# Hybrid decoder layer on eight cores: instructions of the opening stage placed in another order on SyncE, GpSimd, ScalarE and VectorE

**Trace summary.** One profiled execution on the slowest core, in us unless ns is written; L12 is line 12 of the kernel. 1 busy time (PEld: TensorE's weight loads), 2 busy tenths in 40 slices (PEclk: granted clock), 3 DMA queues, 4 the chain that ended last, 5 costly groups with the idle time before them and its releaser, 6 DMA issues.

```text
span 595.1 us, 11186 instructions; the slowest of 8 cores (589.1 to 595.2 us)
## 1 busy us (share of the span) xinstructions
PE 560.6 (94%) x4164; PEld 531.2 (89%) x4164; DVE 394.7 (66%) x676; ACT 316.1 (53%) x594; POOL 296.7 (50%) x319
## 2 busy tenths in 40 slices
PE   5997899699999999999999999999999999999995
PEld 4997788598989979899998878989999999999994
DVE  3979726768476679856767886766667676664442
ACT  5584456354353555565454764545766766454330
POOL 5634147534141427547354567573987988600000
PEclk7998899799999999999999997998999999999997
DMA  8669563416152442415022323663776746035601
GB/s 240 194 203 251 151 212 99 123 54 148 49 115 98 94 121 71 111 51 120 6 59 50 144 72 106 206 196 95 255 236 222 248 163 229 39 97 196 191 5 72
DMA packets 34741, 80.20 MB, mean 135 GB/s; under 512 B 6528, under 2 KB 15104, under 8 KB 34560
## 3 DMA queue, kind: packets, MB, share of 16 engines
q1 hardware_dynamic: 34688, 79.49, 45.0%
HBM read 68.45 MB, written 1.05 MB: 117 GB/s over the span
## 4 chain that ended last, share of the span: by engine, by line
PE 60%; issue 9%; DMA 8%; POOL 7%; DVE 6%; ACT 5%; SPq 4%; POOLq 0%; DVEq 0%; ACTq 0%
PE proj L212 8%; PE proj L214 8%; PE proj L213 8%; PE turned L212 6%; PE turned L213 6%; PE turned L214 6%; DMA k_t<-k_tmp 4%; SPq L637 3%; PE z L212 3%; PE z L214 3%; PE z L213 3%; DMA x_tok<-in_x_tokens 3%; POOL gate L830 2%; PE z L1849 2%; POOL k_tmp L806 2%
## 5 line engine op out<-in xcount | busy, mean ns | idle before, releaser
L212 PE MATMUL proj<-x_hi,wk_hi 128*128 128x256 f32 x256 | 75.1, 294 | 4.4 <-DVE wk_lo L1308 3.4
L958 POOL TENSOR_TENSOR up_lo<-up_raw,up_hi 128x1024 fp32r<-128x1024 f32 x28 | 68.2, 2447 | 20.6 <-ACT up_hi L1223 20.4
L213 PE MATMUL proj<-x_lo,wk_hi 128*128 128x256 f32 x256 | 73.0, 285 | 0.0
L214 PE MATMUL proj<-x_hi,wk_lo 128*128 128x256 f32 x256 | 72.9, 285 | 0.0
L824 POOL COPY carry<-keep 128x2 f32<-128x2 f32 (+1 forms) x56 | 10.4, 186 | 108.8 <-DVE keep L1385 54.4
L212 PE MATMUL proj<-wv_hi,x_hi 128*128 128x512 f32 x128 | 53.4, 417 | 2.2 <-DVE wv_lo L1308 2.2
L212 PEld LDWEIGHTS proj<-x_hi,wk_hi 128*128 128x128 f32 x256 | 49.5, 193 | 5.3 <-DVE wk_lo L1308 3.7
L214 PE MATMUL proj<-wv_hi,x_lo 128*128 128x512 f32 x128 | 50.8, 397 | 0.0
L213 PE MATMUL proj<-wv_lo,x_hi 128*128 128x512 f32 x128 | 50.7, 396 | 0.0
L780 POOL TENSOR_TENSOR x_lo<-x_raw,x_hi 128x512 fp32r<-128x512 f32 x30 | 38.6, 1292 | 23.0 <-ACT x_hi L1010 23.0
L213 PEld LDWEIGHTS proj<-x_lo,wk_hi 128*128 128x128 f32 x256 | 49.6, 194 | 0.0
(11 more groups left out here) (314 smaller groups left out, 1930.3 us busy)
## 6 DMA issues: line engine op xcount, KB each, us to landing
up_raw<-in_w_up SPq DMA_DIRECT2D x30, 512.0 KB, 4.8
wd_raw<-in_w_down SPq DMA_DIRECT2D x16, 704.0 KB, 6.1
w_raw<-in_w_first SPq DMA_DIRECT2D x17, 512.0 KB, 7.3
k_t<-k_tmp SPq DMA_DIRECT2D x64, 128.0 KB, 2.4
x_raw<-in_x_tiles SPq DMA_DIRECT2D x28, 256.0 KB, 3.0
x_tok<-in_x_tokens SPq DMA_DIRECT2D x14, 512.0 KB, 3.8
up_raw_more<-in_w_up SPq DMA_DIRECT2D x14, 512.0 KB, 4.4
wo_raw<-in_w_o SPq DMA_DIRECT2D x8, 512.0 KB, 4.0
```

Source lines behind the costliest of these rows:

```text
L212: pe.matmul(out, sh, mh, start=first and i == 0, stop=False)
L213: pe.matmul(out, sh, ml, start=False, stop=False)
L214: mm = pe.matmul(out, sl, mh, start=False, stop=last and i == n - 1)
L958: pool.tensor_tensor(m["up_lo"][:, i % 4], up_raw(i).rearrange("p (k f) -> p k f", k=KD), m["up_hi"][:, i % 4].bitcast(F32), ALU.subtract) ...
```

**Timings so far.**

| what | value |
|---|---|
| time, median of 3 runs | 597.33 us (597.17 to 598.8) |
| the profiled execution's own time | 597.11 us |
| its span on the slowest core (core 5) | 595.2 us |
| spans of the 8 cores | 589.1 to 595.2 us |
| PE busy | 560.6 us, 94% of the span |
| PE weight loads busy | 531.2 us, 89% |
| DVE busy | 394.7 us, 66% |
| ACT busy | 316.1 us, 53% |
| POOL busy | 296.7 us, 50% |
| DMA | 80.20 MB, mean 135 GB/s, 255 GB/s in the fullest slice |

**Computes.**

```python
h = rmsnorm(x, norm1_g)
proj = h @ w_in                                 # columns: a_in | q | k | v | p_in
y_a = chunked_sgu(a_in, ...)                    # gelu, RMSNorm of v, causal 128-chunks
y_b = stick_breaking_attention(q, k, v)         # 8 heads of 64, all 2048 keys
y_c = causal_pool_mixer(p_in, ...)              # trailing means over 2, 4, 8, 16 tokens
x = x + rmsnorm_per_head([y_a, y_b, y_c]) @ w_o
x = x + conv_gated_ffn(rmsnorm(x, norm2_g), w_up, conv_w, conv_b, w_down)
return rmsnorm(x, final_g)

# causal_pool_mixer, per group g with window w
d = (csum - shifted csum) / min(pos + 1, w) - p
y = d @ pool_w[g]                               # then times pool_scale
```

**Modification.** Six edits, all of them of order.

1. SP: the four loads of tile 6's x are issued ahead of that tile's first token load and of the moves of K jobs 0 and 1.
2. POOL: all seven additions of `add_windows` are done in one run ahead of the loop, after `bring_carry(1)`; `subtract_token` is done in step 2, and was in step 3. The ranges of steps 0 to 2 go, and with them a wait.
3. ACT: the wait for the gain vector `g1` stands behind the first `high_x` and was ahead of it.
4. ACT: V's weight chunks 2 and 3 come ahead of `keep_rms(NT - 1)`, chunks 4 to 7 between and behind the two `high_k`, and all of them ahead of `square_tokens(NT - 2, 0)`.
5. DVE: `low_w(W_K + 7)`, the last of K's eight low parts, comes ahead of `spread_rms(NT - 1)`.
6. DVE: the four copies into `comb` come behind `mean_rms(X_PREV)`; they stood ahead of the `q_halo` copies.

```diff
@@ sync
             load_w(W_V + 4)
             load_w(W_V + 6)
+            for q in range(XQ):
+                load_x(NT - 2, q)
             load_tokens(NT - 2, 0)
             move_k(0)
             move_k(1)
-            for q in range(XQ):
-                load_x(NT - 2, q)
             load_tokens(NT - 2, 1)
@@ gpsimd
             bring_carry(0)
             bring_carry(1)
+            pool.wait_ge(xlo_done, XQ * (place_of(NT - 2) + 1))
+            add_windows(range(len(window_steps)))
 
             for n in range(NU + AV_LAG):
...
-                if n == 0:
-                    add_windows(range(0, 3))
                 if n == 2:
-                    pool.wait_ge(pow_done, place_of(NT - 3) + 1)
-                    add_windows(range(5, 7))
-                if n == 3:
                     subtract_token()
-                if n == 1:
-                    add_windows(range(3, 5))
@@ scalar
-            act.wait_ge(g_loaded, 16)
             for q in range(XQ):
                 high_x(X_OWN, q)
+                if q == 0:
+                    act.wait_ge(g_loaded, 16)
                 high_w(2 * q)
...
             high_w(W_V)
             high_w(W_V + 1)
+            high_w(W_V + 2)
+            high_w(W_V + 3)
             keep_rms(NT - 1)
+            high_w(W_V + 4)
+            high_k(0)
+            high_w(W_V + 5)
+            high_k(1)
+            high_w(W_V + 6)
+            high_w(W_V + 7)
             square_tokens(NT - 2, 0)
-            high_k(0)
-            high_w(W_V + 2)
-            high_k(1)
-            for w in range(W_V + 3, W_END):
-                high_w(w)
             for q in range(XQ):
                 high_x(NT - 2, q)
@@ vector
             low_w(W_K + 6)
+            low_w(W_K + 7)
             spread_rms(NT - 1)
-            low_w(W_K + 7)
-            dve.wait_ge(const_ready, 5)
-            dve.wait_ge(const_zero, 3)
-            for half in range(2):
-                rs = slice(half * HD, (half + 1) * HD)
-                for e in range(2):
-
-                    dve.tensor_copy(m["comb"][rs, e, e * HD:(e + 1) * HD], ident[rs, rs]).then_inc(comb_ready, 1)
             dve.wait_ge(q_halo_zero, 1)
...
             mean_rms(X_PREV)
+            dve.wait_ge(const_ready, 5)
+            dve.wait_ge(const_zero, 3)
+            for half in range(2):
+                rs = slice(half * HD, (half + 1) * HD)
+                for e in range(2):
+
+                    dve.tensor_copy(m["comb"][rs, e, e * HD:(e + 1) * HD], ident[rs, rs]).then_inc(comb_ready, 1)
             take("v", 1)
```

**After the run.** New time over old: 0.9906, so faster.

The changed kernel takes 592.8 us in the median of its runs, against 597.33; the ratio of the two is 0.9906 (0.9881 to 0.993). It was measured twice more, on two other chips, at 0.9870 (0.9846 to 0.9893) and 0.9896 (0.9860 to 0.9933). The mean of the three, 0.9891, is 6.5 us. The forecast was 587.5, 9.8 us less than before. Of the five runs of each kernel one was slow (609.44 us, with four cores at a lower granted clock, and 635.43 us); the other four have medians of 591.8 and 597.33, and the ratio goes by these. The sign came as told. The 591.8 lies above the likeliest case's 585.5 to 590 and near the upper end of the whole range of 582.5 to 592.5; the 592.8 lies just outside it.

The account below looks back on a forecast made before the run. PE was taken as the bound, nine tenths busy or more nearly everywhere, with gaps in the first 120 us. Terms 0.3 + 4.0 + 1.4 + 3.7 + 1.4 = 10.8 of 597.1 gave 586.3 (core 1: 588.1); taken 587.5, range 582.5 to 592.5.

Parts of the forecast that it names:

- the likeliest case: The terms add up as told, for a whole-kernel time of 585.5 to 590 us; chance 0.55.
- Head: At the start, ACT's first copy no longer waits for the gain vector: 0.3 us, bounds 0 and 1.2.
- K's last low part: Near 54 us, PE's 2.60 us wait becomes 0 to 0.8; up to 4.0 us earlier, contained in V's term.
- V's weights: DVE's run of four V low parts starts 3.9 us earlier, scores(0) at 72.4 instead of 76.36: 4.0 us.
- All this is hidden: Later-landing x, tokens and K moves, and the gate at 80.7, lie behind PE's V halves, scores and job 3.
- Loads and K wait: Earlier token squares and gate end V's wait at job 5, 1.4 us; K wait before scores(5) shrinks 5.0 to 1.3, 3.7 us.
- Clock at scores(5): Tile 6's halo scores run at full clock after the shorter wait, 2.05 instead of 3.46 us: 1.4, bounds 0 and 1.4.
- Pooled sums: POOL's seven additions ahead of the loop fill idle time, and `subtract_token` fits in step 2: cost 0, at most 2.8 us.
- (a): The K wait before scores(5) stays, so it and the clock give nothing: 591.4 to 593.5 us; chance 0.21 for 590 to 594.
- Rival (c): Loads, not ACT's order, hold V's weights; 1.3 us of clock won and lost again: 597 us; chance 0.04.
- Rival (d): K's first moves starve behind x and tokens, PE idles before scores(0): 3.5 us slower, 600.6; chance 0.03.
- no wait for V at job 5: PE's 1.23 us wait for V's low part there and its 0.2 us twin vanish: 1.4 us, bounds 0 and 1.4.

Follow-up runs that it names:

- u_dve: The changed kernel with K's last low part put back behind `spread_rms` on DVE; ratio to the kernel before 0.9917.
- u_loads: The changed kernel with SP's old load order put back, tile 6's x behind the first token load and K's first two moves; ratio to the kernel before 0.9893.
- u_both: The changed kernel with both SP's old load order and ACT's old order of the copies put back; ratio to the kernel before 0.9924.
- only_act: The kernel before with ACT's new order of the copies alone; ratio to the kernel before 0.9955.
- u_pool_loads: The changed kernel with POOL's additions and subtraction back in the loop and SP's old load order; ratio to the kernel before 0.9921.
- u_act: The changed kernel with ACT's old order of the copies put back; ratio to the kernel before 0.9994.
- u_pool: The changed kernel with POOL's seven additions and the token subtraction put back into the loop; ratio to the kernel before 0.9924.
- the second square: Changed kernel, POOL's old additions, SP's old loads, or both put back: ratios 0.9891, 0.9924, 0.9893, 0.9921; K waits 1.89, 1.97, 2.52, 4.31 us.
- run 4: Not a follow-up run: in "V's run 4 us earlier" it is DVE's run of four V low parts, forecast to start 4 us earlier.
- fold_hk: The changed kernel with the folds ahead of the queries' halo copies and K job 4's high part ahead of ACT's step 2 gates; ratio to the kernel before 0.9844.

**Why the prediction was right in sign and short in size.**

**Head.** Forecast 0.3, measured 0.9 at PE's first transposes. ACT's first x copy did move ahead of the gain vector (3.67, against 7.49). Load landings scatter by nearly as much, so this is a size with little weight.

**K's last low part.** The wait went as told: of the 3.4 us 0.8 is left, the granted clock is 1.00 on every core from 56 to 60, and PE was at its next work at 57.55, forecast 57.9 to 58.7. The forecast also said that this gain is not added to V's. `u_dve` shows it: with the wait put back, the time is the same within the intervals.

**V's weights, 4.0: the step that failed.** Its first half was right: the run of four starts 3.9 us earlier in the mean, forecast 3.9. The sentence "The run, the folds and the last two low parts take as long as before" was wrong with the new load order, and so was the end of the part on loads: "All this is hidden". From the run's start to the last low part's end it took 8.1 us before and 9.9 after, and from there to scores(0) 3.3 before and 4.3 after. The first 1.8 is tile 6's low parts on POOL beside DVE: on some cores beside the folds (three in up to 4.2 instead of 2.13, the fourth in 1.38 instead of 0.42), on others beside the last two low parts of V (2.41 instead of 1.41). `u_loads` shows it as the cause: folds of 2.13 on every core and 8.4 us to the last low part. So do all kernels together: from the start of V's run to scores(0) it is 11.3 to 12.1 us in the five with the old load order and VectorE's folds in their old place (before, `u_loads`, `u_both`, `only_act`, `u_pool_loads`), and 13.7 to 15.0 in the six executions with the new one (the change's three, `u_act`, `u_pool`, `u_dve`). The forecast had looked at what the loads do to ACT's and SP's next transfers, and had itself named the slowdown of DVE beside POOL, but looked for it at `comb`, and not at the engine that x goes to next. The Trainium skill, "GPSIMD Engine Reference", section "1. Specifications", names the SBUF interfaces that POOL and VectorE share; the folds agree, 4.17 beside POOL and 2.13 without. The `comb` copies, for which that rule had been weighed, took 0.6 us on 17 of 24 cores in their new place, and 1.5 to 2.8 on the seven on which they lay beside POOL's next low parts; nothing waited for them.

The other 1.0 us is the clock, a cost that the forecast had not placed here. PE, early at V's halves, stands still for up to 4.6 us. The stretch ahead of scores(0) on core 5, before and after (busy of PE, PEld, DVE, ACT, POOL; granted clock; DMA):

```profile
73.06:76.36 3.30, 2.87 (x12) 2.28 (x13) 0.44 (x2) 1.26 (x2) 1.45 (x2) 1.00 1.00 274
...
76.00:79.80 3.80, 3.80 (x10) 2.81 (x9) 0.93 (x3) 0.00 (x0) 3.80 (x6) 0.50 0.75 231
```

After, PE is busy without a gap and at 0.50, so at 1.2 GHz; before, it ran at 1.00. In the 3.3 us ahead of scores(0) the granted clock is below 0.7 on 19 of 24 cores after, and was on 2 of 8 before. So a wait that is only moved takes its low clock along: the 2.60 at K's weights had one behind it, and the waits at V's weights have theirs.

**Loads and K wait, 3.7 and 1.4.** The K wait fell by 2.9 to 1.9 (forecast 3.7, to 1.3), and the rest of the stretch by 1.0. Of the working's steps the squares' time and POOL's free way held, the first gate's time did not. But its credit was given wrongly. It named the additions as what stands in front of job 4's low part, and the second square shows that they stand there only as long as the gates are late, which the load order ends by itself. What is left, 1.8 to 2.1 us, is serial: on core 5 scale at 102.73, high part 103.46, low part 104.17, moves issued from 105.84 over 2.5 us, scores(5) at 110.29, together 7.6 us, the 7.5 of the forecast. PE is simply there before. Counted from scores(0), in the mean of the three executions, PE comes to the wait after 28.0 us (forecast 28.4) and job 5 is scaled after 22.4 (forecast 22.2). The chain had its size, and these two differences are the 0.6 us by which the wait is longer than forecast.

**Clock at scores(5), 1.4.** Measured 1.1: of 24 cores in three executions, 16 have the halo scores at 2.0 to 2.1 us, as at the full clock. They had waited 1.6 to 2.2 us. The forecast had drawn on waits of 0.8 and 1.23. The Trainium skill, "TensorE: Matmul & The Clock Gate", section "What's actually happening", has the low clock as the default; behind the 2.18 us wait of core 5 the scores took 2.83, behind 2.16 on core 6 they took 2.03. By that rule the term would have been 0. The rows give both outcomes for the same length of wait, so neither "kept" nor "lost" holds for all cores.

**Pooled sums, 0.** Right as a cost: they fill idle time, 78.8 to 84.4. As a gain in the K wait they are 0.1 us beside the new loads.

**The rivals.** The measured time falls where (a) had its range, but not by (a): the K wait did not stay. Rival (c) had the outcome in part and not the cause: PE's earliness was lost in the wait for V and in the clock, as it says, but this took some 3 us, not all, and loads did not hold V's weights, as V's run started as early as forecast. Rival (d) did not happen: no core waits for K's first moves.

Of the marks that were to show it, these came: no wait over 1 us for `wk_lo` and no low clock behind it, V's run 4 us earlier, no wait for V at job 5, a K wait of 0.5 to 2 (1.9 in the mean). These did not: scores(0) at 72 to 74 (76.0 in the mean; by its own words wrong above 75), scores(5) at 101 to 103 (105.9).

**What to carry to other kernels.**

- A load that is queued earlier brings forward every engine that works on it. Write down when each of them will run, and what runs beside it: here POOL's low parts of a later tile cost DVE 1.8 of the 3.9 us won.
- What one edit of order is worth depends on the other. The new load order is a loss of 0.007 beside ACT's old order (0.9994 against 0.9924) and costs nothing beside the new one (0.9891 against 0.9893). Test them as a square.
- Before work is moved out of the way, see whether it had covered a landing. The slot that it leaves needs work that is ready: the folds, moved there, brought scores(0) forward by 3 to 4 us and the mean span by 2.0, and the kernel with them is the version to keep (0.9867; 0.9844 with K's high part ahead of the gates, which was not told apart from it).

**What the runs showed of the hardware.**

- VectorE beside GpSimd: three folds of 128x512 float32 take 2.13 us alone, 3.1 to 5.2 where GpSimd's subtractions lie beside all or part of them; those take 2.9 to 3.6 us for two beside VectorE, where they take 2.5 alone.
- The granted clock fell behind some waits of 1.9 to 2.4 us and not behind others of 1.6 to 2.2, even on cores of one execution (it fell behind 2.18 on core 5 and not behind 2.16 on core 6).
- Four moves of K of 128 KB each are issued over 2.5 us and the last lands 2 us later; in `fold_hk`, started 0.6 us earlier in the mean (1.3 on core 5), their issue took 3.1 to 3.7 us and ended no earlier.
- The time at which a core's load lands scatters by some 4 us between the cores of an execution (55.2 to 58.8 for the start of ACT's first copy of V), so what one core shows of a landing holds for that core only.
